# Post-norm factors by token, later hybrid heads and gates, looser PSUM waits, and narrow gate products in a four-layer transformer

**Profile.** One profiled execution on the slowest core, in us unless ns is written; L12 is line 12 of the kernel. 1 busy time (PEld: TensorE's weight loads), 2 busy tenths in 40 slices (PEclk: granted clock), 3 DMA queues, 4 the chain that ended last, 5 costly groups with the idle time before them and its releaser, 6 DMA issues.

```text
span 2835.7 us, 50169 instructions
## 1 busy us (share of the span) xinstructions
PE 2749.1 (97%) x18314; PEld 2484.2 (88%) x18314; DVE 1945.8 (69%) x2757; ACT 1379.4 (49%) x1931; POOL 518.3 (18%) x487
## 2 busy tenths in 40 slices
PE   8999999999999999999999999999999999999998
PEld 8998988888888899988888888899878889987887
DVE  6675678777744787678777754676667766666775
ACT  5434555554544557555555444453445454344553
POOL 1150025444411000023444411000000020000001
PEclk9999999999999999999999999999999999999999
DMA  7455445555555455445555555444544555554454
GB/s 253 156 176 182 151 147 178 187 183 187 187 188 185 140 168 164 134 142 171 185 185 185 185 187 186 153 163 161 179 144 149 168 182 173 165 176 143 148 170 141
DMA packets 132569, 482.61 MB, mean 170 GB/s; under 512 B 15040, under 2 KB 15296, under 8 KB 132288
## 3 DMA queue, kind: packets, MB, share of 16 engines
q1 hardware_dynamic: 130608, 475.06, 51.1%
q10 hardware_dynamic: 1808, 5.39, 0.6%
HBM read 477.25 MB, written 2.10 MB: 169 GB/s over the span
## 4 chain that ended last, share of the span: by engine, by line
PE 90%; DVE 5%; ACT 2%; POOL 2%; issue 1%; DMA 0%; DVEq 0%; ACTq 0%; POOLq 0%
PE BANK L462 32%; PE BANK L457 28%; PE BANK L463 16%; PE BANK L478 8%; DVE WLO L1324 1%; PE BANK L839 1%; PE BANK L532 1%; ACT WHI L890 1%; PE BANK L469 1%; PE BANK L829 1%; PE BANK L849 0%; POOL M L2058 0%; DVE TM L1346 0%; PE BANK L676 0%; POOL M L2061 0%
## 5 line engine op out<-in xcount | busy, mean ns | idle before, releaser
L1324 DVE TENSOR_TENSOR WLO<-RING,WHI 128x1024 fp32r<-128x1024 f32 x902 | 1112.9, 1236 | 664.5 <-ACT WHI L890 657.7
L890 ACT ACTIVATE WHI<-RING 128x1024 fp32r<-128x1024 f32 x902 | 954.0, 1059 | 1144.4 <-PE BANK L463 636.2
L462 PE MATMUL BANK<-H,WHI 128*128 128x512 f32 x2560 | 917.8, 403 | 14.7 <-DVE H L1334 9.8
L457 PE MATMUL BANK<-H,WHI 128*128 128x256 f32 x4160 | 764.8, 286 | 22.3 <-DVE H L1334 19.0
L463 PE MATMUL BANK<-H,WLO 128*128 128x256 f32 x2560 | 719.8, 281 | 0.0
L457 PEld LDWEIGHTS BANK<-H,WHI 128*128 128x128 f32 x4160 | 653.2, 193 | 28.9 <-issue 23.2
L462 PEld LDWEIGHTS BANK<-H,WHI 128*128 128x128 f32 x2560 | 483.0, 189 | 136.0 <-issue 15.3
L457 PE MATMUL BANK<-H,WLO 128*128 128x256 f32 x2080 | 590.2, 284 | 0.0
L462 PE MATMUL BANK<-BIGR,WHI 128*128 128x512 f32 x1536 | 539.9, 396 | 3.4 <-DVE BIGR L1957 3.4
L463 PEld LDWEIGHTS BANK<-H,WLO 128*128 128x128 f32 x2560 | 485.5, 190 | 1.7 <-issue 1.0
L463 PE MATMUL BANK<-BIGR,WLO 128*128 128x256 f32 x1536 | 431.0, 281 | 0.0
(11 more groups left out here) (281 smaller groups left out, 2348.3 us busy)
## 6 DMA issues: line engine op xcount, KB each, us to landing
RING<-w SPq DMA_DIRECT2D x902, 512.0 KB, 3.3
X<-xT ACTq DMA_DIRECT2D x4, 512.0 KB, 9.9
outT<-M SPq DMA_DIRECT2D x3, 512.0 KB, 2.9
TB<-tab ACTq DMA_DIRECT2D x1, 1216.5 KB, 5.5
V<-vec ACTq DMA_DIRECT2D x1, 644.0 KB, 8.6
TM<-BIG ACTq DMA_DIRECT2D x16, 32.0 KB
TM<-BIG ACTq DMA_DIRECT2D x8, 64.0 KB
outT<-M SPq DMA_DIRECT2D x2, 256.0 KB, 3.2
```

The lines of the kernel that those rows point to most:

```text
L457: last = mm(bank[:, 0:T], wt[s][:, kk, :], x, start=start and n == 0, stop=stop and n == 2)
L462: mm(bank[:, :], WHI[s][:, kk, :], both, start=start, stop=False)
L890: A(WHI[at % SPLIT][:, :, :], RING[at % RAW][:, :].rearrange("p (k n) -> p k n", k=UB), ACT.Copy)\
L1324: TT(WLO[at % SPLIT][:, :, :], RING[at % RAW][:, :].rearrange("p (k n) -> p k n", k=UB), WHI[at % SPLIT][:, :, :].bitcast(f32), ALU.subtra ...
```

**Starting point.**

| what | value |
|---|---|
| median of three runs | 2840.71 us (2835.01 to 2843.76) |
| profiled execution | 2837.55 us, span 2835.7 us |
| TensorE matmul busy | 2749.1 us (97%) |
| VectorE busy | 1945.8 us (69%) |
| ScalarE busy | 1379.4 us (49%) |
| chain that ended last | PE 90%, DVE 5%, ACT 2%, POOL 2% |
| granted TensorE clock, mean | 0.99 |

**Computes.**

```python
x = x + rms_norm(m, mix_post_g[layer])          # m: the mixer's output
f = channel_mixer(rms_norm(x, ffn_pre_g[layer]), ...)
x = x + rms_norm(f, ffn_post_g[layer])
...
def hybrid_layer(x, ...):                        # twice
    p = split_columns(rms_norm_2(x, norm_g) @ w_in)
    fox = forgetting_attention(...) * silu(p["fox_g"])
    diff = rms_norm_2(differential_attention(...), diff_norm_g) * (1 - lambda_init) * silu(p["diff_g"])
    moba = moba_attention(...) * silu(p["moba_g"])
    gla = rms_norm_2(gla_chunked(...), gla_norm_g) * silu(p["gla_g"])
    mixed = concatenate([fox, diff, moba, gla], axis=-1)
    return x + mixed @ w_out
```

**Change tried.**

- Post-norm: the sums of squares are made per token into two columns of a bank, so that the mean, root and reciprocal act on 128x2 elements instead of 128x256; VectorE puts the two factors on a diagonal, and a matmul with ones (`spread`) makes the 128x256 factor in PSUM, which the first multiply reads there.
- `occupy` puts matmuls of the identity into banks whose contents are not used: seven around `spread`, six before the query products, seven before the products of the recurrent branch.
- The first products of a values run, of the pooled run and of the gates run wait for fewer freed banks.
- The hybrid layers' head generators start two units later; the gates become five parts with the last one in two halves, later by up to nine units; the products with the mixed heads wait at five places instead of four.
- The gate outputs (16 of 16 blocks in each of two layers) use three matmuls of 256 columns per block instead of one of 512 and one of 256; VectorE no longer adds two halves there.

```diff
-        RUN_GATES = Run(16, KT, "f", "H", "f", Z_G, wide=True)
+        RUN_GATES = Run(16, KT, "f", "H", "f", Z_G)
...
-        GATE_AT = {"gla": 98, "fox": 106, "diff": 114}
+        GATES = (("gla", 0, 4), ("fox", 0, 4), ("diff", 0, 4), ("moba", 0, 2), ("moba", 2, 4))
+        GATE_AT = (98, 113, 115, 119)
+        MIXED_STARTS = (0, 4, 8, 12, 14)
...
+            def occupy(bank, n):
+                for _ in range(n):
+                    mm(bank[:, 0:T], ident, tcol("ones", T), start=True, stop=True)
...
-                    pe.wait_ge(sem("bank_free"), o0 + 4 * max(quad - 1, 0))
+                    pe.wait_ge(sem("bank_free"), o0 + 4 * (quad - 1) if quad else o0 - 2)
...
                 pe.wait_ge(sem("bank_free"), o0)
+                if u0:
+                    occupy(banks[0], 2)
+                    spread(BANK[o0 % BANKS])
+                    occupy(banks[0], 5)
...
+            def sums_by_token():
+                at = lambda t: BANK[7][:, T + t:T + t + 1]
+                tokens_of = lambda tile, t: TM[:, tile, t * P:(t + 1) * P]
+                pe.wait_ge(sem("sq_added"), 15 * step_no(c, "added"))
+                mm(at(0), tokens_of(4, 0), ones[:, 0:1], start=True, stop=False)
+                pe.wait_ge(sem("sq_done"), 16 * step_no(c, "event"))
+                mm(at(0), tokens_of(3, 0), ones[:, 0:1], start=False, stop=True)
+                mm(at(1), tokens_of(4, 1), ones[:, 0:1], start=True, stop=False)
+                mm(at(1), tokens_of(3, 1), ones[:, 0:1], start=False, stop=True).then_inc(sem("summed"), 1)
+            def spread(bank):
+                pe.wait_ge(sem("diagonal"), step_no(c, "diagonal"))
+                mm(bank[:, 0:T], ones, TM[:, 11, :], start=True, stop=True).then_inc(sem("spread"), 1)
...
-                    if not isinstance(i, int) or o >= BANKS and not (led and i == 1 and j < BANKS - 1):
+                    if r in (RUN_POOLED, RUN_GATES) and isinstance(i, int) and i == 0:
+                        pe.wait_ge(sem("bank_free"), o0 - 4 if j < 2 else o0 + 1)
+                    elif not isinstance(i, int) or o >= BANKS and not (led and i == 1 and j < BANKS - 1):
...
                             if r.src == "LRU" and isinstance(i, int) and i == 0 and j == 0:
+                                if k == 0:
+                                    occupy(BANK[o0 % BANKS], 7)
...
             def queries():
+                pe.wait_ge(sem("bank_free"), c["output"] - (BANKS - 1))
+                occupy(BANK[c["output"] % BANKS], 6)
...
-                    later(62, heads("fox", l, o0 + 13, o0 + 33)), later(74, gla_heads(l, o0 + 29)),
-                    later(78, heads("diff", l, o0 + 21, o0 + 41)), later(102, heads("moba", l, o0 + 29, o0 + 45)),
-                    later(103, head_norm(M[:, 4:8, :], (BANK[5], BANK[5]))))
+                    later(62, heads("fox", l, o0 + 13, o0 + 33)), later(76, gla_heads(l, o0 + 29)),
+                    later(80, heads("diff", l, o0 + 21, o0 + 41)), later(104, heads("moba", l, o0 + 29, o0 + 45)),
+                    later(105, head_norm(M[:, 4:8, :], (BANK[5], BANK[5]))))
...
             def post_norm(name, l, pre, pl):
                 squares(1)
-                mean(D_MODEL, TM[:, 10, :])
-                reciprocal(TM[:, 10, :])
+                dve.wait_ge(sem("summed"), c["summed"])
+                TS(small(MEAN_COL, 2), BANK[7][:, T:T + 2], 1.0 / D_MODEL, EPS, ALU.mult, ALU.add).then_inc(sem("mean_sq"), 1)
+                dve.wait_ge(sem("root"), step_no(c, "rstd"))
+                then(v.reciprocal(small(RECIP_COL, 2), small(ROOT_COL, 2)))
+                TT(TM[:, 11, :].rearrange("p (a t) -> p a t", a=2), ident.rearrange("p (a t) -> p a t", a=1).broadcast_to([P, 2, P]),
+                   small(RECIP_COL, 2).rearrange("p (a t) -> p a t", t=1).broadcast_to([P, 2, P]), ALU.mult)\
+                    .then_inc(sem("diagonal"), 1)
```

More of the change, by code:

```diff
@@ L263, in head_bank @@
             return BANK[5 if a.banks == 2 and h % 2 else 7][:, 0:T]
+        MEAN_COL, ROOT_COL, RECIP_COL = 2, 4, 6
         RS_COL, ROOT_1, NEG_LAM, LAM_E, TOP8, LRU_C, FOX_F, SM = 0, 8, 12, 14, 16, 24, 32, 40
@@ L311, in program, with gate_out, gate_z @@
         GROUP_OUT = {"gla": Z_GQ, "fox": Z_FQ, "diff": Z_DQ, "moba": Z_MQ}
-        GATE_AT = {"gla": 98, "fox": 106, "diff": 114}
-        def group_out(group):
-            return slice(GROUP_OUT[group], GROUP_OUT[group] + 4)
-        def group_gate(group):
+        GATES = (("gla", 0, 4), ("fox", 0, 4), ("diff", 0, 4), ("moba", 0, 2), ("moba", 2, 4))
+        GATE_AT = (98, 113, 115, 119)
+        MIXED_STARTS = (0, 4, 8, 12, 14)
+        def gate_out(n):
+            group, lo, hi = GATES[n]
+            return slice(GROUP_OUT[group] + lo, GROUP_OUT[group] + hi)
+        def gate_z(n):
+            group, lo, hi = GATES[n]
             at = Z_G + 4 * GROUPS.index(group)
-            return slice(at, at + 4)
+            return slice(at + lo, at + hi)
         HEADS_AB, HEADS_1 = 8, 16
@@ L583, in step @@
                                 pe.wait_ge(sem("hid_lo"), hid + k + 1)
-                            if r.src == "MIXED" and isinstance(i, int) and i == 0 and j == 0 and k % 4 == 0:
+                            if r.src == "MIXED" and isinstance(i, int) and i == 0 and j == 0 and k in MIXED_STARTS:
                                 pe.wait_ge(sem("mixed_lo"), step_no(c, "mixed"))
@@ L660, in post_norm @@
             def post_norm(name, l, pre, pl):
-                sums()
+                sums_by_token()
                 new_tiles()
@@ L815, in heads @@
                     pe.wait_ge(sem("gla_taken"), l + 1)
-                    pe.wait_ge(sem("head_mean"), 4 * l + 2)
                 if kind == "moba":
@@ L844, in heads @@
                         h = k - 1
+                        if kind == "diff" and h == 0:
+                            pe.wait_ge(sem("head_mean"), 4 * l + 2)
                         pe.wait_ge(sem("p_normalised"), h0 + h + 1)
@@ L1068, in post_norm @@
             def post_norm(name, l, pre, pl):
-                root(TM[:, 10, :])
+                act.wait_ge(sem("mean_sq"), step_no(c, "rstd"))
+                A(small(ROOT_COL, 2), small(MEAN_COL, 2), ACT.Sqrt).then_inc(sem("root"), 1)
                 c["lead"], c["scale"] = (pre, pl), True
@@ L1233, in diff_norm @@
                 act.wait_ge(sem("p_head_taken"), HEADS_1 + 12 * l + 8)
-                yield from head_norm(M[:, 0:4, :], M[:, 4:8, :], 4)
+                yield from head_norm(M[:, 0:4, :], M[:, 4:8, :], 8)
             def heads(kind, l, free=0):
@@ L1275, in swap, with gate @@
                 yield
[L1277 to L1280, removed]
+            def gate(n, l, g0):
+                act.wait_ge(sem("bank_free"), g0 + 4 * GROUPS.index(GATES[n][0]) + GATES[n][2])
+                z = BIG[:, gate_z(n), :]
                 A(z, z, ACT.Silu).then_inc(sem("silu"), 1)
                 yield
-                act.wait_ge(sem("gated_heads"), 4 * l + GROUPS.index(group) + 1)
-                A(BIGR[:, group_out(group), :], z, ACT.Copy).then_inc(sem("mixed_hi"), 1)
+                yield
+                act.wait_ge(sem("gated_heads"), len(GATES) * l + n + 1)
+                A(BIGR[:, gate_out(n), :], z, ACT.Copy).then_inc(sem("mixed_hi"), 1)
                 yield
@@ L1292, in hybrid @@
                     *(later(at, swap(l, n, o0)) for n, at in enumerate((44, 53, 60, 68))),
-                    later(62, heads("fox", l)), later(76, gla_heads(l)), later(78, heads("diff", l)),
-                    later(102, heads("moba", l)), later(102, diff_norm(l)),
-                    *(later(at, gate(group, l, o0 + 45)) for group, at in GATE_AT.items()))
+                    later(62, heads("fox", l)), later(78, gla_heads(l)), later(80, heads("diff", l)),
+                    later(104, heads("moba", l)), later(104, diff_norm(l)),
+                    *(later(at, gate(n, l, o0 + 45)) for n, at in enumerate(GATE_AT)))
             def last_gate(l):
                 drain_side(c)
-                whole(gate("moba", l, c["gates"]))
+                whole(gate(len(GATES) - 1, l, c["gates"]))
             schedule(Engine(
@@ L1370, in lead @@
                 post, (pre, pl) = c["lead"]
+                if post:
+                    dve.wait_ge(sem("spread"), step_no(c, "spread"))
                 for p in range(UB):
@@ L1375, in lead @@
                         if post:
-                            STT(TM[:, 8 + k % 2, :], M[:, k, :], vcol(post[0], KT * post[1] + k), TM[:, 10, :],
+                            STT(TM[:, 8 + k % 2, :], M[:, k, :], vcol(post[0], KT * post[1] + k), BANK[o0 % BANKS][:, 0:T],
                                 ALU.mult, ALU.mult).then_inc(sem("dve_step"), 1)
@@ L1791, in _, with head_norm @@
             LAM0 = [0.8 - 0.6 * float(np.exp(-0.3 * l)) for l in (0, 1)]
-            def head_norm(values, squares, banks, gain, out, summed):
+            def head_norm(values, squares, banks, gain, out, summed, root_later):
```

(26 more changed lines are left out.)

**After the run.** Run time went down by 1.2%.

The changed kernel takes 2807.51 us (median of four runs, 2800.11 to 2808.70) where the kernel before takes 2841.47 us: ratio 0.9879, interval 0.9855 to 0.9902. The profiled execution takes 2808.70 us, with a span of 2806.9 us against 2835.7 us. TensorE's matmuls are busy for 2761.5 us, 12.4 us longer than before with the fillers and the narrow gates in it, so TensorE idles 41 us less (28.8 + 12.4). Of these, 22.3 us are the fillers' own busy time: waits that are filled, not removed. The mean granted clock rose from 0.990 to 0.997.

A forecast was written before the change was run, and what follows sets the result against it. TensorE, busy for 2749.1 of 2835.7 us, was taken to bound the kernel. The terms -5 - 5 - 2 - 8 + 5 = -15 us, with a little taken off, gave 2827 us, range 2815 to 2841.

The forecast's parts named there:

- 4 us per hybrid layer: Values run: later heads, split last gate and looser bank waits save 4 us per layer, 8 us in all.
- 8 less 5: Hybrid layers: 8 us saved by later heads, split gate and looser waits, against 5 us added by narrow gates.
- Narrow gates cost 5 us: Gate products: 0.363 us per narrow block against 0.353 wide adds 0.010 x 512 = 5 us on the path.
- VectorE's spared additions are off the path: Gate outputs: the additions VectorE no longer makes are off the path, so no saving was counted for them.
- Post-norms, 10 us forecast: Four post-norms: 5 us saved by two-column factors and 5 us by fillers bringing the clock up earlier.
- the shorter factor: Post-norms: two-column mean, root and reciprocal save 2.3 us against about 1.0 us added; about 1.2 us, four times.
- the clock: Post-norms: matmuls filling the wait bring the clock up earlier, 1.2 us on each, 5 us.
- The two other filled waits: Fillers before the query products and the recurrent branch's products: 2 us saved together.
- The discount: Whole sum of -15 us: a little taken off, since a removed wait often reappears at the next dependence.

**Why the prediction was wrong.**

The direction was right, the size was not: 2827 us was forecast with a range down to 2815, and 2807.51 us was measured. The main cause of the gain is the hybrid layers' new order of heads, norm roots and gates (the diff norm's root starts later too, which the shown diff leaves out). Put alone on the kernel before, it makes it 14.5 us faster (ratio 0.9949). With it alone taken out of the changed kernel, 25 of the 34 us are lost (ratio 0.9969 in place of 0.9879); in the traces the two layers' values, gate and output products are then 20 us longer.

- **The step that failed: 4 us per hybrid layer.** The prediction credited the later heads, the split last gate and the looser bank waits with 4 us per layer, sized on the values run alone with its 5.05 us of waiting. The traces show 11.6 us of waits per layer from the values run to the output product, of which 9.0 us went. The longest, 3.3 us, stood in the gate products. The lower clock behind these waits was not counted at all, though it was counted at the post-norms: the granted clock was 0.98 over the values run and 0.98 over the gates, and is 1.00 in both now. The values run became 7.0 us shorter where its waits fell by 4.2. What one fall of the clock costs shows in the changed kernel with the old order: both its values runs have 4.0 us of waits, and the one in which the granted clock was 0.50 for 3.4 us takes 110.21 us, the other 108.53. That is 1.7 of the remaining 2.8 us; the last 1.1 us stay open. The two hybrid layers together gave 20.8 us after the price of the narrow gates; the prediction had 8 less 5, 3 us.
- **What the long waits were.** The 2.42 us before the linear attention was TensorE waiting for the last head of the forgetting attention, which VectorE copied out of PSUM only behind an addition of 1.22 us for the rotation of other heads. The kernel before, in order of time:

```profile
2071.98 1.22 DVE L1734 TENSOR_TENSOR BIG<-BIG,TM 128x1024 f32<-128x1024 f32 x1
2073.12 0.42 DVE L1938 COPY BIG<-BANK 128x256 f32<-128x256 f32 x1
...
2073.64 0.67 PE L795 MATMUL BANK<-BIG 128*128 128x256 f32 x2 [2.42 <-issue]
```

With only the start numbers of the linear-attention and diff heads two units later, the copy ends 2.9 us before that product, the wait is gone and the values run is 4.7 us shorter. The 3.3 us wait in the gates was a jam on ScalarE, again before the change:

```profile
2184.82 1.28 ACT L1208 ACT_TABLE_LOAD   x1
2186.11 1.06 ACT L1208 ACTIVATE M<-M 128x1024 f32<-128x1024 f32 x1
2186.62 0.61 DVE L1918 TENSOR_REDUCE SMALL<-TM 128x1 f32<-128x128 f32 x2
2187.19 1.28 ACT L1281 ACT_TABLE_LOAD   x1
2188.49 1.06 ACT L1281 ACTIVATE BIG<-BIG 128x1024 f32<-128x1024 f32 x1
...
2190.52 1.28 ACT L1252 ACT_TABLE_LOAD   x1
...
2191.81 0.40 ACT L1252 ACTIVATE TM<-TM,SMALL 128x128 f32<-128x128 f32 x1
...
2194.14 1.20 PE L829 MATMUL BANK<-TM,BIG 128*128 128x256 f32 x2 [3.26 <-DVE BIG L1938]
```

A root, a gate's Silu and a softmax's exponential follow each other, each with its table load of 1.28 us, and the exponential that a head waits for starts 7 us after the first load. Its input, the rows' maxima from VectorE, was ready at 2187.23, so it stood 4.6 us behind other work on ScalarE, a weight unit's rounding of 1.05 us among it. With the whole new order the same wait is at most 0.4 us; which of its parts does it (roots, gates or head starts) was not tested one by one.
- **Narrow gates cost 5 us: not seen in the changed kernel.** On the kernel before, narrow gates alone made it 8 us slower (ratio 1.0028, 1.0006 to 1.0049), of which its trace shows 1.7 us in the gates and 3.2 us in output products that ran at the slower of two paces. In the changed kernel, wide gates gave 2808.08 us against 2807.51: nothing that can be told. The claim that VectorE's spared additions are off the path failed with the new order: with wide gates the first layer has 5.1 us of waits, one of them for a weight's low half, and 2.6 us with narrow ones. The columns themselves cost 1.7 us per layer, 3.4 us in all: the 5 us were worked out with 0.363 us per narrow block, where the gates' blocks take 0.360.
- **Post-norms, 10 us forecast, 6.5 us measured.** Half of the forecast was for the shorter factor, half for the clock. The factor by token shortened the second post-norm's gap by 0.8 us (forecast 1.2). Three of the four gained 2.2 to 2.4 us, the third lost 0.4 us, as the clock fell there all the same. The two halves of the sum are not separate, either: with all fillers taken out, the runs around the first two post-norms took 425.87 and 238.73 us, against 425.62 and 238.39 us before the change and 423.19 and 236.13 us after it. The factors by token alone gained nothing there, since more of the products ran at the lower clock. That kernel took 2812.89 us, about 12 us more by the ratios.
- **The two other filled waits, 2 us forecast:** 1.5 us at the query products and 0.2 us in the recurrent branch in these two traces.
- **The discount was misplaced.** The prediction took a little off because a wait that is removed often reappears at the next dependence. Waits do reappear: with the new order alone on the kernel before, 2.7 us stood at the output product (1.7 before) and 1.0 us in the gates at a weight's low half. In the changed kernel 1.3 us of these are left, with wide gates put back into it 2.7 and 1.0 us again, so the narrow gates remove them. The looser bank waits took 1.1 and 0.8 us per layer besides.

By the medians the parts do not add: the new order is worth 14.5 us alone and 25 us with the rest in place (13.2 and 20 us in the traces), and the narrow gates go from a loss of 8 us to nothing. These differences barely exceed their errors: the intervals of the ratios reach 5 to 10 us to either side, so the split between the smaller parts is not settled to better than that.

**What to carry to other kernels.**

Where side work is dealt out between the products of a full TensorE, read the waits of every stage it runs through, with the clock behind them, and not only those of one stage. Where a softmax's exponential, a norm's root and a gate's Silu meet on ScalarE, look for the product that waits behind them: here 3.3 us, 0.4 us in the new order. A shorter wait may pay nothing if the clock falls behind it; here a few matmuls into an unused bank held the clock at three of four post-norms. A change that costs by itself may be free beside another that makes its saving count, so test it in both surroundings.

**What the runs showed of the hardware.**

**Two paces at one clock.** The same wide products ran at one of two steady paces, at a granted clock of 1.00, in different executions. Feed-forward stretch, changed kernel:

```profile
1400.00:1700.00 300.00, 300.00 (x1701) 260.30 (x1700) 206.63 (x240) 145.26 (x177) 117.46 (x113) 1.00 0.58 186
```

and the changed kernel with the hybrid layers' old order, whose program is the same there:

```profile
1400.00:1700.00 300.00, 300.00 (x1733) 264.54 (x1732) 208.59 (x240) 146.87 (x178) 115.28 (x112) 1.00 0.61 190
```

Per block of two matmuls that is 0.353 and 0.346 us (0.347 from start to start); in these traces each stretch keeps its pace to its end, and the output products of one execution can differ: in the changed kernel the first ran at 0.353 and the second at 0.347 us per block, with 1.3 us of waits in both. Over the 1024 blocks of one up projection it makes 7 us, so that medians of single kernels here can differ by more than their parts, and stages of traces are compared instead. What chooses the pace is open. Of the output products in the eight traces, one of eight behind wide gates and five of eight behind narrow ones ran at the slower pace, so a link to the gates is neither shown nor excluded. The narrow products take 0.360 us per block in the kernel before, in the changed one and in that with the old order, so they are 0.007 or 0.014 us dearer than wide ones. The Trainium skill, "TensorE: Matmul & The Clock Gate", section "Back-to-back issue gap", gives a gap of N/2.4 + 2.5 ns for isolated matmuls at the full clock; as an estimate from it, a narrow block would be 2.5 ns dearer than a wide one. The measured 7 or 14 ns decide.

**The clock at one wait, two outcomes.** At the third post-norm TensorE waits for GpSimd's sums. The changed kernel, then the same kernel with the old order in its hybrid layers, which come later:

```profile
1253.92 0.38 PE L562 MATMUL BANK<-TB,TM 128*128 128x1 f32 x2 [1.95 <-POOL TM L2093]
...
1257.01 1.06 PE L571 MATMUL BANK<-TM,TB 128*128 128x256 f32 x2
```

```profile
1253.49 0.38 PE L558 MATMUL BANK<-TB,TM 128*128 128x1 f32 x2 [1.97 <-POOL TM L2086]
...
1255.69 0.70 PE L567 MATMUL BANK<-TM,TB 128*128 128x256 f32 x2 [0.17 <-DVE TM L1556]
```

After the same wait the spreading matmuls took 1.06 us in one, at the 1.2 GHz level, and 0.70 us in the other, where the clock held; the granted clock from 1243 to 1280 us was 0.91 and 1.00. The Trainium skill, "TensorE: Matmul & The Clock Gate", section "Part 1: The HAM clock gate", calls the number of slow matmuls at a kernel's start run-variable; in the middle of a kernel these two executions differ in the same way.
